# Sums of squares for the norms of differential attention: two rounded products in place of one plain 32-bit product

**Profile.** The page is one execution under the profiler, slowest core; times in us unless marked ns, Lnnn a source line. Parts: engine busy times, 40 slices in busy tenths (PEclk is TensorE's granted clock), DMA queues, the critical chain, the costliest instruction groups (busy, mean ns, idle before and its releaser), DMA issues.

```text
span 1189.3 us, 17015 instructions
## 1 busy us (share of the span) xinstructions
PE 1152.0 (97%) x6439; PEld 967.0 (81%) x6444; DVE 844.7 (71%) x1413; ACT 590.2 (50%) x1069; POOL 65.1 (5%) x73
## 2 busy tenths in 40 slices
PE   5899999998999999999999989999999999999998
PEld 5899787876899987777777767888888888788898
DVE  5787666679857246888988884998789686853351
ACT  5663455455555446666576655332665223642230
POOL 1029400101000000000000000000000000000000
PEclk9899999999999999999999999999999999999999
DMA  9967222221164322122221233222321423323321
GB/s 342 342 221 268 87 71 65 79 63 55 41 226 177 107 89 71 36 90 71 89 71 37 89 117 132 89 89 90 90 75 54 150 93 107 90 87 107 98 89 46
DMA packets 36210, 130.43 MB, mean 110 GB/s; under 512 B 4272, under 2 KB 6576, under 8 KB 35616
## 3 DMA queue, kind: packets, MB, share of 16 engines
q1 hardware_dynamic: 32560, 112.74, 28.4%
q0 software_dynamic: 3280, 16.29, 4.0%
q10 hardware_dynamic: 288, 0.31, 0.1%
HBM read 121.72 MB, written 6.29 MB: 108 GB/s over the span
## 4 chain that ended last, share of the span: by engine, by line
PE 82%; DVE 9%; ACT 3%; issue 3%; DMA 2%; SPq 0%; DVEq 0%; ACTq 0%
PE bank L461 25%; PE bank L463 25%; PE bank L462 25%; PE bank L527 2%; DMA raw<-in_chunks 2%; DVE wl L1755 2%; PE bank L675 2%; PE bank L801 1%; ACT wh L1096 1%; PE bank L629 1%; ACT qf L1158 1%; DVE stat L1910 1%; DVE ca L2197 1%; DVE ptl L1937 1%; DVE prob L1932 0%
## 5 line engine op out<-in xcount | busy, mean ns | idle before, releaser
L461 PE MATMUL bank<-hl,wh 128*128 128x512 f32 x888 | 361.8, 407 | 0.9 <-DVE u L2211 0.9
L463 PE MATMUL bank<-hh,wh 128*128 128x512 f32 x888 | 347.1, 391 | 0.0
L462 PE MATMUL bank<-hh,wl 128*128 128x512 f32 x888 | 346.3, 390 | 0.0
L1096 ACT ACTIVATE wh<-raw 128x1024 fp32r<-128x1024 f32 x185 | 191.1, 1056 | 188.9 <-PE bank L463 178.1
L1755 DVE TENSOR_TENSOR wl<-raw,wh 128x1024 fp32r<-128x1024 f32 x185 | 224.8, 1240 | 76.9 <-ACT wh L1096 76.3
L461 PEld LDWEIGHTS bank<-hl,wh 128*128 128x128 f32 x888 | 167.1, 188 | 38.0 <-issue 4.8
L463 PEld LDWEIGHTS bank<-hh,wh 128*128 128x128 f32 x888 | 166.7, 188 | 36.4
L462 PEld LDWEIGHTS bank<-hh,wl 128*128 128x128 f32 x888 | 167.3, 188 | 33.6 <-issue 3.1
L2197 DVE SCALAR_TENSOR_TENSOR ca<-u,vt,ca 128x512 f32<-128x512 f32 x232 | 157.8, 744 | 0.0
L462 PE MATMUL bank<-oh,wl 128*128 128x512 f32 (+1 forms) x256 | 94.1, 368 | 0.0
L463 PE MATMUL bank<-oh,wh 128*128 128x512 f32 (+1 forms) x256 | 94.1, 368 | 0.0
(11 more groups left out here) (319 smaller groups left out, 1770.2 us busy)
## 6 DMA issues: line engine op xcount, KB each, us to landing
raw<-in_chunks SPq DMA_DIRECT2D x193, 512.0 KB, 3.7
ada_a<-in_chunks SPq DMA_DIRECT2D x8, 512.0 KB, 11.3
ada_b<-in_chunks SPq DMA_DIRECT2D x8, 512.0 KB, 9.2
x<-in_x POOLq DMA_DIRECT2D x4, 512.0 KB, 10.7
mem_scratch<-kvm POOLq DMA_DIRECT2D x1, 2048.0 KB, 8.1
x<-in_x POOLq DMA_DIRECT2D x1, 2048.0 KB, 9.3
x_scratch<-x POOLq DMA_DIRECT2D x1, 2048.0 KB, 8.3
kvm<-mem_scratch POOLq DMA_DIRECT2D x1, 2048.0 KB, 9.3
```

The lines of the kernel that those rows point to most:

```text
L461: pe.matmul(o, a[0], b[1], start=start, stop=False, **kw)
L462: pe.matmul(o, a[1], b[0], start=False, stop=False, **kw)
L463: return pe.matmul(o, a[0], b[0], start=False, stop=stop, **kw)
L1096: act.activation(wh[:, SLOT[nxt]], raw[:, RAW_SLOT[nxt]], ACT.Copy).then_inc(s.w_hi, 1)
```

**Starting point.**

- time, median of 3: 1189.58 us (1189.51 to 1192.24)
- span of the profiled execution (its own time is known only as this span): 1189.3 us
- busy over the span: TensorE, VectorE, ScalarE: 97%, 71%, 50%
- mean granted TensorE clock: 0.996 of full speed
- 440 to 475 us (heads 0 and 1): TensorE, VectorE, ScalarE busy: 35.00, 22.01, 22.44 us of 35
- 550 to 590 us (heads 3 and 4): the same: 40.00, 35.58, 26.07 us of 40
- 670 to 700 us (head 7): the same: 27.79, 26.57, 17.61 us of 30
- waits of TensorE from 400 to 720 us: 2.2, 0.9 and 0.7 us, once each

**Reference program.**

```python
q = rms_norm_2(q.reshape(B, S, H, 2, d), qn_g)      # H = 8, d = 64
k = rms_norm_2(k.reshape(B, S, H, 2, d), kn_g)
...
    s = jnp.einsum("bhmqd,bhmkd->bhmqk", qblk, kt) * scale + bias
    p = jax.nn.softmax(s, axis=-1)
    a = p[:, :, 0] - lam * p[:, :, 1]
    return jnp.einsum("bhqk,bhkd->bhqd", a, vt)
...
o = rms_norm_2(o, subln_g) * (1.0 - lambda_init)    # over 128 features of a head
o = o.reshape(B, S, DIFF_WIDTH) * jax.nn.silu(gate)

def rms_norm_2(x, g, eps=1e-6):
    return x * lax.rsqrt(jnp.mean(x * x, axis=-1, keepdims=True) + eps) * g
```

**Change tried.** The squares of queries and keys of heads 1 to 7, and of the outputs of all 8 heads, are put into a new tile `sqr` as two float32r parts: ScalarE squares once more with a rounded output (high), and VectorE subtracts that from the full square (low). `total` then adds two rounded products with float32r ones or blocks. TensorE waits for VectorE's low part where it had waited for ScalarE's square. The sum of an output's squares (`subln`) moves from the end of tile 1 to tile 2 of the next head, behind two pieces. VectorE's three new subtractions of a head all stand in tile 1. The matrix of ones gets a tile and a load of its own.

```diff
+SQUARES = [name for j in range(8) for name in ([("q", j + 1)] if j < 7 else []) + ([("sub", j - 1)] if j else [])
+           + ([("k", j + 1)] if j < 7 else [])] + [("sub", 7)]
+SQ = {name: n + 1 for n, name in enumerate(SQUARES)}
...
+        ... ("sqr", [P, 4, S], F32R)
-        cst = sb("cst", [P, K_BLOCKS])
+        cst, ones_r = sb("cst", [P, K_ONES]), sb("ones_r", [P, P], F32R)
...
             def subln(j):                                    # TensorE
-                pe.wait_ge(s.of_copied, j + 1)
-                total(("sub", j), [rs], ones)
+                pe.wait_ge(s.sq_lo, SQ["sub", j])
+                total(("sub", j), [sqr[:, 1, :], sqr[:, 0, :]], ones_r)
...
                 for tt in range(4):
                     at, half = (10 * tt, 5) if 0 < j < 7 else (8 * tt, 4)
-                    pieces(fill, at, half)
+                    if tt == 2 and j > 0:
+                        pieces(fill, at, 2)
+                        subln(j - 1)
+                        pieces(fill, at + 2, half - 2)
+                    else:
+                        pieces(fill, at, half)
                     if tt % 2 == 0:
                         diff_scores(j, tt)
                     if tt in (1, 2) and j < 7:
-                        pe.wait_ge(s.squared, 4 + 2 + 2 * j + tt)
-                        total(("dns", 2 * j + 1 + tt), [norms[:, tt - 1, :]], blocks)
+                        pe.wait_ge(s.sq_lo, SQ["qk"[tt - 1], j + 1])
+                        total(("dns", 2 * j + 1 + tt), [sqr[:, 2 * tt - 1, :], sqr[:, 2 * tt - 2, :]], blocks_r)
...
                     pieces(fill, at + half + 2, half - 2)
-                    if tt == 1 and j > 0:
-                        subln(j - 1)
...
                 act.activation(rs, ps[7][:], ACT.Square).then_inc(s.of_copied, 1)          # ScalarE
+                act.activation(sqr[:, 0, :], ps[7][:], ACT.Square).then_inc(s.sq_hi, 1)
...
                         square_q(tt)
+                        act.activation(sqr[:, 2 * tt, :], qf[:, tt, :], ACT.Square).then_inc(s.sq_hi, 1)
...
+            def square_lo(what, j):                          # VectorE
+                i = ("q", "k", "sub").index(what)
+                dve.wait_ge(s.sq_hi, SQ[what, j])
+                if what == "sub":
+                    dve.wait_ge(s.of_copied, j + 1)
+                else:
+                    dve.wait_ge(s.squared, 4 + 2 * j + i + 1)
+                at = 2 * i % 4
+                dve.tensor_tensor(sqr[:, at + 1, :], norms[:, i, :], sqr[:, at, :].bitcast(F32), ALU.subtract)\
+                   .then_inc(s.sq_lo, 1)
...
                         dve.reduce_max(stat[:, 0, col:col + 1], bank(("D", u_, m))[:, 0:w], AX, negate=True)\
                            .then_inc(s.negmax, 1)
+                    if tt == 1 and j < 7:
+                        square_lo("q", j + 1)
...
                     if tt == 1:
+                        if j:
+                            square_lo("sub", j - 1)
                         conv(4, j)
+                        if j < 7:
+                            square_lo("k", j + 1)
...
             ahead(("dg", 7))
+            square_lo("sub", 7)
```

More of the change, by code:

```diff
@@ L48 @@
 LAMBDA_INIT = 0.8 - 0.6
-K_IDENT, K_ONES, K_FREQ, K_BLOCKS, K_SEL = 0, 128, 256, 257, 385
+K_IDENT, K_FREQ, K_ONES, K_BLOCKS, K_SEL = 0, 128, 129, 257, 385
 K_COLS = 385 + 4 * P
@@ L145 @@
 SIGNALS = {
-    "const_in": "identity, ones and frequencies loaded", "rows_in": "packed vectors loaded",
+    "ones_in": "ones loaded", "sq_hi": "differential squares: hi", "sq_lo": "lo",
+    "const_in": "identity and frequencies loaded", "rows_in": "packed vectors loaded",
     "tables_in": "masks, distances, slopes and blocks loaded",
@@ L363, in build @@
             [("u", [P, C, PAD + S], F32)])
-        cos, sin, gzb, sel, x, xT, kd, y = shared([("cos", [P, S], F32), ("sin", [P, S], F32), ("gzb", [P, 4, S], F32),
+        cos, sin, gzb, sel, x, xT, kd, sqr, y = shared([("cos", [P, S], F32), ("sin", [P, S], F32), ("gzb", [P, 4, S], F32),
                                                ("sel", [P, 4, P], F32R)],
                                               [("x", [P, T, D], F32)],
-                                              [("xT", [P, C, S], F32)], [("kd", [P, 2, 2, S], F32R)],
+                                              [("xT", [P, C, S], F32)], [("kd", [P, 2, 2, S], F32R), ("sqr", [P, 4, S], F32R)],
                                               [("y", [P, C, S], F32)])
-        cst = sb("cst", [P, K_BLOCKS])
-        ident, ones, freq = cst[:, K_IDENT:K_IDENT + P], cst[:, K_ONES:K_ONES + P], cst[:, K_FREQ:K_FREQ + 1]
+        cst, ones_r = sb("cst", [P, K_ONES]), sb("ones_r", [P, P], F32R)
+        ident, freq, ones = cst[:, K_IDENT:K_IDENT + P], cst[:, K_FREQ:K_FREQ + 1], ones_r[:].bitcast(F32)
         masks = sb("masks", [P, 2, P], BF16)
         ident_b = sb("ident_b", [P, P], BF16)
-        dist, slopes, blocks, xk = shared([("dist", [P, S], F16), ("slopes", [P, 8, P], F16), ("blocks", [P, P], F32)],
+        dist, slopes, blocks_r, xk = shared([("dist", [P, S], F16), ("slopes", [P, 8, P], F16), ("blocks_r", [P, P], F32R)],
                                           [("xk", [P, 2, 2, MEM], F32R)])
@@ L572, in _ @@
                 banks.close(ins, ("mk", h, "k"))
+                if h == 1:
+                    pe.wait_ge(s.ones_in, 16)
                 if h > 0:
@@ L783, in _ @@
                 pe.wait_ge(s.squared, 4 + 1 + pair)
-                total(("dns", pair), [norms[:, pair, :]], blocks, bank=7 - pair)
+                total(("dns", pair), [norms[:, pair, :]], blocks_r[:].bitcast(F32), bank=7 - pair)
                 by_pair("dv", 2, pair, H, 2)
@@ L995, in _ @@
                 pool.dma_start(x[:, tt, :], t["x"][0, tt * P:tt * P + P, :]).then_inc(s.x_in, 16)
+            pool.dma_start(ones_r[:], t["consts"][:, K_ONES:K_ONES + P].bitcast(F32R)).then_inc(s.ones_in, 16)
             for n, name in enumerate(("lambda_q1_2", "lambda_k1_2", "lambda_q2_2", "lambda_k2_2")):
@@ L1006, in _ @@
             pool.dma_start(slopes[:].rearrange("p a n -> p (a n)"), t["consts_h"][:, S:S + 8 * P]).then_inc(s.tables_in, 16)
-            pool.dma_start(blocks[:], t["consts"][:, K_BLOCKS:K_BLOCKS + P]).then_inc(s.tables_in, 16)
+            pool.dma_start(blocks_r[:], t["consts"][:, K_BLOCKS:K_BLOCKS + P].bitcast(F32R)).then_inc(s.tables_in, 16)
             pool.wait_ge(s.h_lo, 8)
@@ L1159, in square_rows @@
                     squares[0] += 1
-            act.dma_start(cst[:], t["consts"][:, 0:K_BLOCKS]).then_inc(s.const_in, 16)
+            act.dma_start(cst[:], t["consts"][:, 0:K_ONES]).then_inc(s.const_in, 16)
             act.dma_start(vt[:], t["vectors"]).then_inc(s.rows_in, 16)
@@ L1236, in _ @@
             act.wait_ge(s.cum_act, 2)
+            act.wait_ge(s.ones_in, 16)
             act.activation(e, e, ACT.Ln, bias=ones[:, 0:1]).then_inc(s.cum_act, 1)
```

**Predicted.** TensorE was taken to bound the differential stage, VectorE a close second. Five heads at 4.7 us (23.5 us), two at 1 us each, less about 0.5 in the last, summed to +25 us: 1214 us, between 1203 and 1223 us.

**After the run.** Change in run time: +3.5%.

| | before | after |
|---|---|---|
| time, median | 1190.07 us (1189.51 to 1192.24) | 1231.97 us (1230.51 to 1233.03) |
| ratio | | 1.0349, 95% interval 1.0336 to 1.0362: slower |
| span of the profiled execution | 1189.3 us | 1230.4 us |
| mean granted TensorE clock | 0.996 | 0.984 |

The waits of TensorE between 400 and 780 us, from the trace after: line that waited, what released it, us in total, times, longest. Two single waits of 0.6 and 0.3 us are left out.

A forecast was written before the change was run, and what follows sets the result against it.

The forecast's parts named there:

- The saving on TensorE: Differential stage: two rounded products replace one plain product in 22 sums, saving about 0.39 us each, 8.6 us in all.
- The wait for the query's difference: TensorE, at the query's sum, waits 4.5 us for VectorE's difference in each of five heads; first two heads 1 us each.
- The wait for the output's sum: TensorE waits for the output's difference, behind a 1.16 us weight split on VectorE; about 1 us allowed per head, five heads.
- The clock: TensorE's granted clock in the differential stage: the forecast had no term for it and counted waits by their length.
- The strongest way to the other side: VectorE reaches the differences early enough, only the saving is left: 1181 us; faster by over 0.3% was given 0.04.

**Why the prediction was right in direction and too low in size.**

The prediction said slower, 1214 us, at most 1223; the kernel took 1231.97 us, +41.9 us where +25 was forecast. The main cause is the wait on VectorE that the change put into TensorE's path, with the fall of TensorE's clock behind it. With that wait alone added to the old kernel, and no new work, the time rose from 1191.11 to 1225.06 us. With all the new work kept and the differences of queries and outputs moved forward in VectorE's queue, it was 1193.44 us.

- **The saving on TensorE: right in kind, somewhat too large.** 0.39 us for each of 22 sums was forecast, 8.6 us. A sum that nothing holds up saves 0.40 us, one of the 14 behind a wait about 0.28 us; 7.1 us in all. The Trainium skill (FP8 and Floating Point Precision, TensorE Precision Notes) says that a true float32 product takes four passes; the trace agrees within 10%, with 0.85 us for the plain product of 512 columns against 0.23 us for a rounded one.
- **The wait for the query's difference: right, a little short.** 4.5 us for each of five heads were read from VectorE's order before the change, where the difference (VectorE's low part of the squares) stands behind three weight splits and the row maxima, and 1 us for each of the first two. Measured were 1.51 and 1.34 us in the first two heads and 4.75 to 5.43 us in the other five, 27.8 us in all. That the wait comes anew in every head was right too: VectorE takes 27.69 us from one set of scores to the maxima of the next head in either kernel, so it is held back by TensorE and doesn't catch up. The prediction called all of that VectorE's own work; 2.93 us of it are a wait for ScalarE's copy of the values, in both.
- **The wait for the output's sum: mis-sized.** About 1 us for each of five heads was allowed; it was 1.75 to 1.79 us in six heads and 0.21 us in a seventh, 10.9 us in all. The difference stands behind one weight split, but that split itself waited 2.68 us for ScalarE, which rounds those weights only after it has copied the keys. Moving this one difference forward, when the query's stood ahead already, took the time from 1210.92 to 1193.44 us.
- **The clock: the step that failed.** The sum treated a wait as worth its own length and had no term for the granted clock, which stood at 1.00 throughout the differential stage before. Behind five of the seven queries' waits it fell to 0.50 for 3 to 5 us of work, and once more in the last head, behind a wait of 2.17 us that the kernel before had too. That costs 10.8 us in the stage; without it the time would by this sum have been about 1221 us, inside the range that was given. With the wait alone added to the kernel before, 21.7 us of waiting cost 34.0 us. The Trainium skill (TensorE: Matmul & The Clock Gate, HAM oscillation — how this bites in real kernels) describes a kernel that waits in every round, falls to half clock and starts each round cold. The trace agrees: the clock was at 0.50 at the start of work behind the 4.79 and 5.43 us waits, and fell within a microsecond of it behind the three others.
- **The strongest way to the other side** was that VectorE would reach the differences early enough, with 1181 us. It didn't happen in the change, whose order forbids it. When the differences of queries and outputs were moved forward, the time was 1193.44 us and not 1181: short waits of 0.5 to 1.2 us, 8.3 us in all, take the place of the saving.

Account of a head, heads 2 to 6: the mean distance of two queries' sums is (690.23 − 511.49) / 4 = 44.7 us, and was 36.8 us. Of these 7.9 us, 7.6 are told apart: 5.0 are the query's wait, 1.8 the output's and 1.8 the clock, less about 1 us saved. Forecast were 4.7.

Open is what decides behind which wait the clock falls. Filling the query's wait in five heads with products that nobody reads kept it up there in all five, but it then fell behind four of the outputs' waits of 1.8 us, and the time fell by 3.9 us only, to 1228.06 us.

**What to carry to other kernels.**

When a product's operand gets a second producer, find where that producer's instruction stands in its engine's queue, and compare its end with the moment at which TensorE arrives; the work itself may cost little and its place much (the whole change came to +41.9 us, and to +2.3 us with two of the three differences of a head moved forward). If the waiting engine also feeds the one that it waits for, the wait doesn't even out: multiply it by the rounds in which that engine is full (here five of seven waits were of 4.75 to 5.43 us, the first two of 1.51 and 1.34). And price a wait of TensorE at more than its length: here 21.7 us of waits alone cost 34.0 us, and 13.4 us of clock were lost in the same stretch.

**What the runs showed of the hardware.**

The granted clock was at 1.00 through the whole stage in the profiled execution of the kernel before. It fell to 0.50 behind every single wait of 3.9 to 5.4 us in an otherwise dense stream: five in the changed kernel, and five in the old kernel with the wait added. It also fell behind some waits of only 1.8 to 2.2 us: four of 1.8 us in the kernel whose long waits were filled, two of 2.2 us where only the query's difference was moved, and in the last head of all these kernels behind a wait of 2.17 or 2.18 us. The kernel before and the one with both differences moved forward have that last wait too, of 2.16 and 2.18 us, and there the clock stayed up. It fell during the wait or within about a microsecond of its end, and came back after 3.5 to 7.3 us. Two executions of one kernel can differ by 5 us along with it (the kernel with filled waits: 1225.3 us at a clock of 0.993 and 1230.5 us at 0.989, means of two each).
